# Products of constants on TensorE at four places where it waits, in a fused attention, DeltaNet and ConvGLU layer

## The chip, the cores and the metric

The kernel runs on the 8 cores of one Trainium2 chip (trn2). Every core runs the same program on other rows of the sequence and never talks to another core. The time of a run is that of its slowest core, in device microseconds (us); smaller is better.

## What is computed

One decoder layer for a sequence of 1024 positions and a width of 1024, in float32. Cut to what matters:

```python
h = x + hybrid_mixer(rms_norm(x, norm1_w), ...)   # mixer, two branches on one input projection
#   A: softmax attention, 3 groups of 4 heads, windows (128,1), (512,4), (2048,16)
#   B: gated DeltaNet, 4 heads of 128: conv on q/k/v, chunked delta rule (a triangular
#      solve in each chunk, then a scan of the state over the chunks), gated output norm
#   y = sigmoid(gate_a) * (o_a @ w_pa) + sigmoid(gate_b) * (o_b @ w_pb);  mixer = y @ w_o
x = h + conv_glu_ffn(rms_norm(h, norm2_w), ...)   # up (1024 -> 2*2816), conv of 3, silu*val, down
return rms_norm(x, final_norm_w)
```

The result is (1, 1024, 1024). Each core writes 128 of the 1024 rows.

## The kernel before

Each core owns the last 128 positions of its (zero-padded) view of the sequence plus a halo of two, 130 columns in all. It computes keys, values and the DeltaNet state over all 1024 positions, and everything else for its own columns alone. The weights come as 130 jobs of 512 KB each, numbered `j`; SyncE (SP) issues their loads in one hand-written order, into a ring of five buffers (`w_raw`), later ten (`w_ext` too). A load waits until TensorE has finished the job that used the buffer before.

Every engine has its own hand-written program, and semaphores (`s_...`) order them. An instruction that waits holds back all that stands behind it on its engine. TensorE (PE) is the engine with the most work. Its program, in order:

- products of the keys and values (split in high and low parts) up to about 217 us;
- `n_front(c)` for c = 0..7 with `own_job(J_AQ + c)` between them, where `own_job(j)` is 8 products of 128x128 weights with 130 or 134 own columns (line 1451, by way of `own_product`). Then it waits for `s_dex` and `s_n` (VectorE's last `n_front`, line 1097, which stands behind `solve_rows(0)` in VectorE's program) and goes on with the decays (lines 1643, 1647);
- attention in five units u: `scores(u)` (1660, 1661), `probsT(u)` (transposes, 1685, 1687), one `own_job`, and `times_v(u)` (1712, 1724). `times_v` waits until VectorE and ScalarE have copied the transposed probabilities out of PSUM (VectorE line 1149);
- `kv_front(c)` (1768, 1773) with `own_job(J_4 + c // 2)`, then `own_job(J_4 + 4)`, the levels of the triangular inverse (1814 and on), and the scan over the chunks;
- `outputs(1)`, `own_job(J_E + 8)`, then a wait for `s_osq` (ScalarE line 912), the sums of squares (1959), and the branch products (`branch`, 1976), with the row that needs ScalarE's square root `orr` (914) between them (1986);
- the output projection, the transposes of h (2018), a wait for the normed h (`hn`, VectorE line 1403), then 44 jobs of the up projection and 22 of the down projection (2037).

SP's queue matters at one more place: after VectorE's second `solve_merge`, `solved_out(1)` issues 16 stores of small blocks (line 575), then one weight load, then SP waits for `s_pv` (all five `times_v` done) and `s_tst` (all stores landed), and issues four loads of 512 KB (line 599: `T`, `TT`) and, behind them in the same queue, the weights of `own_job(J_4 + 4)`. VectorE too waits for `s_tst` ahead of its part of `kv_front`.

`ident` and `ones` are 128x128 constants in SBUF. At the very start PE runs 16 products of `solT`, a tile that was set to zero, while it waits for the first loads (line 1497).

Of the kernel before, what the change touches and what calls it, by code (L numbers as in the profile page):

```python
# [23 lines left out]
P = 128  # L24
# [53 lines left out]
J_G2, J_KT, J_K, J_V, J_AK, J_AV, J_AQ, J_Q, J_Z, J_G = 0, 2, 4, 8, 12, 16, 22, 26, 30, 34  # L78
# [26 lines left out]
def split_no(j):  # L105

    return j - J_K if j < J_AQ else j - J_DN + J_AQ - J_K
# [29 lines left out]
def build_program():  # L137
# [20 lines left out]
    A = es.enter_context(nc.psum_tensor("A", [P, 4 * BANK], F32))  # L158
    B = es.enter_context(nc.psum_tensor("B", [P, 4 * BANK], F32))
# [48 lines left out]
    ident, ones, U, Ls = (cst[:, i, :] for i in range(4))  # L208
# [92 lines left out]
    s_ev = sem("job_psum_read")  # L301
# [55 lines left out]
    def bank(t, i):  # L357
        return t[:, i * BANK:(i + 1) * BANK]
# [4 lines left out]
    def wait_weights(eng, j):  # L363

        if split(j):
            eng.wait_ge(s_lod if on_dve(j) else s_lop, low_count(j))
        else:
            eng.wait_ge(raw_sem(j), raw_count(j))
# [52 lines left out]
    def own_room(j):  # L421

        return bank(A, 2 + j % 2 if attention_own(j) else j % 4)

    def own_ring(j):

        return j - 1 if J_Z <= j < J_4 + 4 else j - 3

    def q2_rooms(k):
        t, first = ((B, 0), (B, 2), (A, 0), (A, 2))[k % 4]  # L430
        return t, first
# [1010 lines left out]
    def _(pe):  # L1442
        mm = nc.tensor.matmul
# [5 lines left out]
        def own_product(j, out, k, x, first, last):  # L1449

            return mm(out, raws[raw_slot(j)][:, k * P:(k + 1) * P], x, start=first, stop=last)  # L1451
# [32 lines left out]
            ins.then_inc(s_kss, 1)  # L1484

        def group2_query(p):

            wait_weights(pe, J_G2 + p)
            for k in range(KT):  # L1490
                ins = own_product(J_G2 + p, bank(A, p)[:, 0:OWN], k, xow[:, k, XO - OWN:XO], k == 0, k == KT - 1)
            ins.then_inc(s_job, 1)
# [16 lines left out]
        for k in range(KT):  # L1509
            if k >= 4:  # L1510
                pe.wait_ge(s_q2a if k % 2 else s_q2d, k // 2 - 1)
            t, i = q2_rooms(k)
# [47 lines left out]
        for i in range(2):  # L1560
            mm(bank(B, 2 + i), ones, dg[:, i * 4:(i + 1) * 4, :].rearrange("p c t -> p (c t)"), start=True,
               stop=True).then_inc(s_rps, 1)
# [9 lines left out]
        for j in range(J_K + 2, J_AV):  # L1572
# [3 lines left out]
            if j == J_K + 2:  # L1576
# [3 lines left out]
                for c in range(NC):  # L1580
                    ins = mm(B[:, 2 * BANK + c * 2 * NH:2 * BANK + (c + 1) * 2 * NH], bap[:, c * P:(c + 1) * P],
                             fold, start=True, stop=True)
# [8 lines left out]
        for j in range(J_AV, J_AQ, 2):  # L1591
# [3 lines left out]
            n = split_no(j) % R_HI  # L1595
# [10 lines left out]
        def own_job(j):  # L1606
            wait_weights(pe, j)
            if j == J_AQ:
                pe.wait_ge(s_xo, 1)
                pe.wait_ge(s_ev, J_AQ)  # L1610
            else:
                pe.wait_ge(s_ev, own_ring(j))
            if j == J_4:
                pe.wait_ge(s_scev, UNITS)
            t = slice(0 if J_Q <= j < J_Z else XO - OWN, XO)
            out = own_room(j)[:, 0:t.stop - t.start]
            for k in range(KT):
                ins = own_product(j, out, k, xow[:, k, t], k == 0, k == KT - 1)
            ins.then_inc(s_job, 1)

        def n_front(c):

            if c >= 2:
                pe.wait_ge(s_dex, c - 1)
            pe.wait_ge(s_gls, c + 1)
            mm(n_room(c, 0), U, gls[:, c % 2].rearrange("p h c -> p (h c)"), start=True, stop=True).then_inc(s_gd, 1)
            if c >= 2:
                pe.wait_ge(s_n, c - 1)
            t = slice(c * P, (c + 1) * P)
            for h in range(NH):  # L1630
                ins = mm(heads(n_room(c, 1))[:, h, :], kT[:, h, t], kT[:, h, t], start=True, stop=True)
            ins.then_inc(s_kk, 1)

        pe.wait_ge(s_ev, J_AV + 4)
        for c in range(NC):
            n_front(c)
            own_job(J_AQ + c)
        pe.wait_ge(s_dex, NC)
        pe.wait_ge(s_n, NC)
        for i, c in enumerate((NC - 2, NC - 1)):  # L1640
            n, (cols, _) = (HALO, P)[i], own_cols(c)
            for h in range(NH):
                ins = mm(heads(bank(B, 2 * i)[:, 0:NH * n], n)[:, h, :], gls[:, c % 2, h, :], U[:, cols], start=True,
                         stop=True)
# [4 lines left out]
        def scores(u):  # L1649

            if u >= 2:
                pe.wait_ge(s_scev, u - 1)
            room = score_room(u)
            for gi, at, n in ((1, GAP, KN[1] // RES), (0, SC0 + (0 if u else GAP0), K0 if u else KHALO)):
                for t in range(4):
                    p, rest = t // 2, t % 2
                    res = u - 1 if u else RES - HALO + rest
                    key0 = res * n if gi else HALO if u else 0
                    w = qs[:, gi, p, u - 1, rest * QR:(rest + 1) * QR] if u else qh[:, gi, p, rest, :]
                    mm(room[t * QR:(t + 1) * QR, at:at + n], w, keys_of(gi, p, key0, n), start=True, stop=True)  # L1660
            mm(room[:, SC2:SC0], perm if u else ident, sc2[:, u, :], start=True, stop=True).then_inc(s_sc, 1)
# [28 lines left out]
        def times_v(u):  # L1690

            pe.wait_ge(s_pta, u + 1)
            pe.wait_ge(s_ptd, u + 1)
            if u == 0:
                pe.wait_ge(s_v2, 80)
                pe.wait_ge(s_v1, 80)
            if u:
                pe.wait_ge(s_oev, max(1, u - 1))
            pt = PT[u % 2]

            every, lower, upper = slice(0, P), slice(0, DH), slice(DH, P)

            def step(block, rows, w, e, first=False, last=False):

                for p in range(2):
                    for hh in range(2):
                        d = slice(hh * DH, (hh + 1) * DH)
                        v = V[rows, block, p * P + hh * DH:p * P + (hh + 1) * DH]
                        row = (2 * p + hh) * QR if u else (2 * p + e) * QR + hh
                        width = QR if u else 1  # L1710
                        out = bank(B, 2 + (u + e) % 2)[d, p * width:(p + 1) * width]
                        ins = mm(out, v, w[rows, row:row + width], start=first and p == 0, stop=last,  # L1712
                                 skip_group_check=True)
                return ins

            def step2(b):

                for p in range(2):
                    for hh in range(2):
                        d = slice(hh * DH, (hh + 1) * DH)  # L1720
                        v = V[:, V_AT[2] + 2 * (u - 1) + b, p * P + hh * DH:p * P + (hh + 1) * DH]
                        at_q = p * QR + 2 * b * QI
                        row = (2 * p + hh) * QR + 2 * b * QI
                        mm(bank(B, 2 + u % 2)[d, at_q:at_q + 2 * QI], v, pt2[:, u % 2, row:row + 2 * QI], start=False,
                           stop=False, skip_group_check=True)

            for e in range(1 if u else HALO):
                res = u - 1 if u else RES - HALO + e
                for b in range(2):
                    step(V_AT[0] + b + (1 if u else 0), every, pt[:, b], e, first=b == 0)  # L1730
                if u:
                    for b in range(2):
                        step2(b)
                else:
                    step(V_AT[2] + 2 * res + 1, every, pt2[:, 2], e)
                v1, at1 = V_AT[1] + 3 * (res // 2), 2 if u else 2 + 2 * e
                if res % 2:
                    step(v1 + 1, upper, pt[:, at1], e)
                    ins = step(v1 + 2, every, pt[:, at1 + 1], e, last=True)
                else:  # L1740
                    step(v1, every, pt[:, at1], e)
                    ins = step(v1 + 1, lower, pt[:, at1 + 1], e, last=True)
            ins.then_inc(s_pv, 1)
# [6 lines left out]
        for u in range(UNITS):  # L1750
            probsT(u)
            if u + 2 < UNITS:
                scores(u + 2)
            own_job(J_Z + 1 + u)
            times_v(u)

        def kv_front(c):
# [196 lines left out]
        own_job(J_E + 7)  # L1954
        outputs(1)
        own_job(J_E + 8)
        pe.wait_ge(s_osq, 1)
        for h in range(NH):
            ins = mm(bank(B, 2)[h * 32:(h + 1) * 32, 0:OWN], ones[:, 0:32], osq[:, h * OWN:(h + 1) * OWN], start=True,
                     stop=True)  # L1960
# [24 lines left out]
        for h in range(NH):  # L1985
            ins = mm(bank(B, h // 2)[:, h % 2 * OWN:(h % 2 + 1) * OWN], bc(ident[:, h * 32:h * 32 + 1], [P, P]), orr[:],
                     start=True, stop=True)
# [29 lines left out]
        for m in range(KT):  # L2017
            ins = nc.tensor.transpose(B[:, 2 * BANK + m * P:2 * BANK + (m + 1) * P], hT[:, m, HALO:OWN], ident)
        ins.then_inc(s_htp, 1)
        for t in range(FT):  # L2020
            for i in range(2):
                j = J_UP + 2 * t + i
                wait_weights(pe, j)
                if 2 * t + i >= 4:
                    pe.wait_ge(s_t2, 2 * t + i - 3)
                for k in range(KT):
                    if j == J_UP:
                        pe.wait_ge(s_hn, k + 1)
                    ins = own_product(j, up_room(t, i), k, hn[:, k, :], k == 0, k == KT - 1)
                ins.then_inc(s_job, 1)  # L2030
        for k in range(FT):
# [3 lines left out]
            for n, (x, w) in enumerate(((gh, w_hi), (gl, w_hi), (gh, w_lo))):  # L2035
                for i in range(2):
                    ins = mm(bank(B, i), x[:, k, :], w[:, split_no(j) % R_HI, i * BANK:(i + 1) * BANK], start=k == 0 and n == 0,  # L2037
                             stop=k == FT - 1 and n == 2)
# [111 lines left out]
```

## Time and profile before

| | |
|---|---|
| median of the runs | 575.95 us (575.68 to 576.23, 2 runs) |
| the profiled execution's own time | 558.49 us |
| span of its slowest core (core 6) | 556.9 us |
| spans of the eight cores | 551.9 to 556.9 us |
| busy time of PE / VectorE / ScalarE / GpSimd | 522.4 / 277.1 / 184.8 / 69.1 us |
| share of PE in the chain that ended last | 85% |

A float32 product of 128 rows appears as two MATMUL and two LDWEIGHTS (PEld) instructions. In a timeline the duration of a group reaches to the modelled end of its last instruction, so groups overlap a little; in the chain of waits they do not.

### The profile page before, as it was taken

Reading aid. Unit: us, or ns where it says so; the run is one execution under the profiler, and the core shown is the slowest. Engines: PE = TensorE matmul, PEld = TensorE weight load, DVE = VectorE, ACT = ScalarE, POOL = GpSimd, SP = SyncE. Lnnn points to the kernel's source line nnn. Section 1 sums busy time; section 2 is a strip of 40 time slices with the busy share of each in tenths; the row PEclk is TensorE's granted clock in tenths of the full one; section 3 lists DMA queues with packets and bytes.
Section 4 is the critical chain, followed back from the end, with each engine's and each line's share of the span. In section 5 each row is a group of like instructions: output and inputs, shape, how many; then the busy total and the mean of one; then the engine's idle time right before and its main releaser. Section 6 shows DMA issues by size and latency. Waiting matters only on the chain.

```text
span 556.9 us, 12383 instructions; the slowest of 8 cores (551.9 to 556.9 us)
## 1 busy us (share of the span) xinstructions
PE 522.4 (94%) x4773; PEld 472.5 (85%) x4773; DVE 277.1 (50%) x544; ACT 184.8 (33%) x319; POOL 69.1 (12%) x53
## 2 busy tenths in 40 slices
PE   7799999999999999978979999999799899999994
PEld 7578588888899999865868889999799899999883
DVE  1791074654532103564672766375252455556894
ACT  1781255353230101112110813422201233335772
POOL 1130411113562132210000010000000000000000
PEclk9899998999999999997697999999979999999998
DMA  7980611211233056643133920037648799999981
GB/s 208 320 272 1 183 44 39 75 39 39 75 82 110 2 172 187 166 161 94 44 91 64 285 91 5 12 105 230 240 136 267 225 282 296 289 300 288 297 294 38
DMA packets 42329, 85.57 MB, mean 154 GB/s; under 512 B 15904, under 2 KB 23328, under 8 KB 42272
## 3 DMA queue, kind: packets, MB, share of 16 engines
q1 hardware_dynamic: 42272, 84.79, 50.2%
q8 instruction: 39, 0.64, 0.5%
q14 instruction: 18, 0.15, 0.1%
HBM read 79.53 MB, written 5.24 MB: 152 GB/s over the span
## 4 chain that ended last, share of the span: by engine, by line
PE 85%; DVE 5%; DMA 4%; issue 3%; ACT 2%; SPq 0%; DVEq 0%; POOLq 0%; ACTq 0%
PE A L1451 24%; PE A L1456 7%; PE A L1457 7%; PE A L1458 7%; PE B L2037 5%; DMA w_raw<-wt 4%; PE A L1976 2%; PE A L1601 2%; PE A L1602 2%; PE A L1603 2%; PE B L1482 2%; PE A L1827 1%; PE B L1894 1%; PE B L1712 1%; PE A L1814 1%
## 5 line engine op out<-in xcount | busy, mean ns | idle before, releaser
L1456 PE MATMUL A<-xh,w_hi 128*128 128x512 f32 (+2 forms) x176 | 67.1, 381 | 1.0 <-DVE xl L984 1.0
L1457 PE MATMUL A<-xl,w_hi 128*128 128x512 f32 (+2 forms) x176 | 65.6, 373 | 0.0
L1458 PE MATMUL A<-xh,w_lo 128*128 128x512 f32 (+2 forms) x176 | 65.4, 372 | 0.0
L1451 PE MATMUL A<-xow,w_raw 128*128 128x130 f32 (+1 forms) x480 | 62.2, 284 | 2.1 <-DMA w_raw<-wt 2.1
L1451 PEld LDWEIGHTS A<-xow,w_raw 128*128 128x128 f32 x480 | 59.3, 200 | 2.5 <-issue 2.5
L381 POOL TENSOR_TENSOR w_lo<-w_raw,w_hi 128x1024 fp32r<-128x1024 f32 x18 | 43.9, 2449 | 123.0 <-ACT w_hi L707 123.0
L1041 DVE SCALAR_TENSOR_TENSOR cs<-pr,prm,cs 128x1024 f32<-128x1024 f32 x24 | 35.3, 1471 | 26.5 <-ACT cs L775 24.8
L1451 PE MATMUL A<-hn,w_ext 128*128 128x130 f32 x384 | 44.0, 275 | 1.7 <-DVE hn L1403 1.7
L1451 PEld LDWEIGHTS A<-hn,w_ext 128*128 128x128 f32 x384 | 43.5, 190 | 1.9 <-issue 1.9
L1456 PEld LDWEIGHTS A<-xh,w_hi 128*128 128x128 f32 x176 | 33.8, 192 | 7.8 <-issue 2.8
L707 ACT ACTIVATE w_hi<-w_raw 128x1024 fp32r<-128x1024 f32 x28 | 29.1, 1054 | 33.5 <-PE A L1603 22.9
L1458 PEld LDWEIGHTS A<-xh,w_lo 128*128 128x128 f32 x176 | 33.8, 192 | 5.5
L1457 PEld LDWEIGHTS A<-xl,w_hi 128*128 128x128 f32 x176 | 33.8, 192 | 4.8
L1451 PE MATMUL A<-hn,w_raw 128*128 128x130 f32 x320 | 36.5, 274 | 0.0
L1451 PEld LDWEIGHTS A<-hn,w_raw 128*128 128x128 f32 x320 | 36.1, 190 | 0.0
L933 ACT ACTIVATE cv<-A,prm 128x128 f32<-128x128 f32 x44 | 20.1, 456 | 45.6 <-PE A L1451 44.6
L1415 DVE SCALAR_TENSOR_TENSOR cv<-A,prm,cv 128x128 f32<-128x128 f32 x44 | 15.4, 350 | 29.5 <-ACT cv L933 29.5
L644 POOL TENSOR_TENSOR frs<-fms,mhalf 128x1 f32<-128x1 f32 x1 | 0.5, 548 | 227.7 <-DVE fms L1434 227.7
L1601 PE MATMUL A<-w_hi,xh 128*128 128x256 f32 x88 | 25.0, 284 | 0.7 <-DVE KTt L1075 0.7
L1602 PE MATMUL A<-w_hi,xl 128*128 128x256 f32 x88 | 24.9, 283 | 0.0
L1603 PE MATMUL A<-w_lo,xh 128*128 128x256 f32 x88 | 24.9, 283 | 0.0
L1035 DVE TENSOR_TENSOR pr<-A,rrow 128x1024 f32<-128x1024 f32 x8 | 9.8, 1224 | 17.2 <-PE A L1458 9.2
(305 smaller groups left out, 994.7 us busy)
## 6 DMA issues: line engine op xcount, KB each, us to landing
w_raw<-wt SPq DMA_DIRECT2D x94, 512.0 KB, 5.5
w_ext<-wt SPq DMA_DIRECT2D x36, 512.0 KB, 5.8
xraw<-xT SPq DMA_DIRECT2D x8, 512.0 KB, 15.0
t_d<-solT SPq DMA_DIRECT2D x4, 512.0 KB, 8.8
V<-v_d SPq DMA_DIRECT2D x6, 256.0 KB, 4.9
v_d<-V SPq DMA_DIRECT2D x1, 1024.0 KB, 7.0
T<-t_d SPq DMA_DIRECT2D x2, 512.0 KB, 7.5
TT<-t_d SPq DMA_DIRECT2D x2, 512.0 KB, 10.0
```

What stands on the lines that cost most here:

```text
L381: ops.tensor_tensor(w_lo[:, n, :], raws[raw_slot(j)], w_hi[:, n, :].bitcast(F32), ALU.subtract).then_inc(s_lod if on_dve(j) else s_lop, 1)
L707: nc.scalar.activation(w_hi[:, n % R_HI, :], raws[raw_slot(j)], ACT.Copy).then_inc(s_hi, 1)
L933: nc.scalar.activation(cv[:, t % 2, i, :], up_room(t, i)[:, HALO:OWN], ACT.Identity, bias=pc(PR_FB + i * FT + t), scale=pc(w)).then_inc(s_ ...
L1041: nc.vector.scalar_tensor_tensor(cs[:, n % 2, :], pr[:, n % 2, 4 - d:4 - d + S], pc(PR_CW + (CONV - 1 - d) * 3 * NH + tile), cs[:, n % 2, ...
L1451: return mm(out, raws[raw_slot(j)][:, k * P:(k + 1) * P], x, start=first, stop=last)
L1456: mm(out, wh, high, start=first, stop=False)
L1457: mm(out, wh, low_, start=False, stop=False)
L1458: return mm(out, wl, high, start=False, stop=last)
L1601: mm(out, xh[:, k, t], wh, start=k == 0, stop=False)
L1602: mm(out, xl[:, k, t], wh, start=False, stop=False)
L1603: ins = mm(out, xh[:, k, t], wl, start=False, stop=k == KT - 1)
L2037: ins = mm(bank(B, i), x[:, k, :], w[:, split_no(j) % R_HI, i * BANK:(i + 1) * BANK], start=k == 0 and n == 0, stop=k == FT - 1 and n == 2)
```

## The change

A new helper `spin(room, n)` issues n products of `ident` and `ones`, 128 columns each, into a PSUM room that nobody reads at that time. It is called at four places of PE's program: 14 products ahead of the wait for `s_dex` and `s_n`, with one added wait for `s_ev`; 14 ahead of `times_v(3)`; 14 ahead of the wait for `s_osq`; 7 ahead of the up projection.

```diff
+        def spin(room, n):
+            for i in range(n):
+                mm(room[:, 0:P], ident, ones, start=True, stop=True)
+
@@ ahead of the decays
             n_front(c)
             own_job(J_AQ + c)
+        pe.wait_ge(s_ev, J_Z - 2)
+        spin(bank(A, 2), 14)
         pe.wait_ge(s_dex, NC)
         pe.wait_ge(s_n, NC)
@@ in the loop over the attention units
             own_job(J_Z + 1 + u)
+            if u == 3:
+                spin(bank(A, 1), 14)
             times_v(u)
@@ ahead of the output norm of the DeltaNet
         own_job(J_E + 8)
+        spin(bank(B, 3), 14)
         pe.wait_ge(s_osq, 1)
@@ ahead of the up projection
         ins.then_inc(s_htp, 1)
+        spin(bank(B, 1), 7)
         for t in range(FT):
```

## Rows read from the trace of the kernel before

**Rows 1.** The page: granted clock in 40 equal slices, tenths.

```profile
PEclk9899998999999999997697999999979999999998
```

**Rows 2.** Span and mean granted clock, slowest core.

```profile
core 6: 556.9 us, clock 0.960
```

**Rows 3.** Waits of PE, core 6: total us, times, longest us.

```profile
PE B L1712 <- DVE pt L1149: 4.1, 2, 3.5
PE B L1643 <- DVE N L1097: 3.5, 1, 3.5
PE B L1959 <- ACT osq L912: 3.4, 1, 3.4
PE A L1451 <- DMA w_raw<-wt: 2.1, 2, 1.6
PE A L1451 <- DVE hn L1403: 1.7, 1, 1.7
```

**Rows 4.** Stretches, core 6: us, PE, PEld, DVE, ACT, POOL, clock, DMA, GB/s.

```profile
246.10:249.40 3.30, 0.00 (x0) 0.00 (x0) 2.54 (x11) 0.00 (x0) 0.00 (x0) 1.00 0.00 0
249.60:256.30 6.70, 6.70 (x36) 4.76 (x36) 0.92 (x3) 1.95 (x5) 0.00 (x0) 0.50 0.47 93
...
266.70:269.90 3.20, 3.20 (x75) 3.05 (x74) 1.62 (x5) 0.81 (x2) 0.00 (x0) 1.00 0.15 33
270.10:276.80 6.70, 6.70 (x49) 4.78 (x50) 4.99 (x10) 0.60 (x1) 0.00 (x0) 0.50 0.15 54
277.00:289.50 12.50, 11.89 (x170) 9.78 (x168) 8.65 (x31) 2.83 (x6) 0.00 (x0) 1.00 0.45 106
289.70:293.00 3.30, 0.00 (x0) 0.00 (x0) 2.94 (x7) 0.00 (x0) 0.00 (x0) 1.00 0.00 0
294.00:300.60 6.60, 6.60 (x44) 5.26 (x43) 0.71 (x3) 0.60 (x1) 0.00 (x0) 0.50 0.25 29
...
400.40:403.10 2.70, 0.00 (x0) 0.00 (x0) 0.96 (x2) 2.21 (x4) 0.00 (x0) 1.00 0.57 174
403.20:409.90 6.70, 6.11 (x33) 5.75 (x34) 2.71 (x7) 0.76 (x2) 0.00 (x0) 0.50 0.26 90
```

**Rows 5.** The same around the wait for the normed h, core 0.

```profile
434.70:436.20 1.50, 0.00 (x0) 0.00 (x0) 0.91 (x3) 0.31 (x1) 0.00 (x0) 0.91 0.86 303
436.40:439.60 3.20, 3.20 (x16) 3.20 (x17) 1.64 (x7) 0.00 (x0) 0.00 (x0) 0.54 0.39 155
```

**Rows 6.** Chain of waits around the first gap: start us, us, what.

```profile
239.72 0.89 PE B L1631 x8
...
251.74 1.91 PE B L1643 x8
253.64 1.71 PE B L1647 x2
```

**Rows 7.** SP, core 6: stores (line 575), loads of T, weights behind them.

```profile
L575 SPq DMA_DIRECT2D t_d<-solTb x8: 447/448/450, 297.6 to 301.1; - x8
DMA to landing us min/median/max: 1.6/1.7/3.0
303.06 0.34 SPq L599 DMA_DIRECT2D T<-t_d  x1
w_raw<-wt SPq DMA_DIRECT2D x1, 512.0 KB, 13.4
```

**Rows 8.** Timelines of PE and ACT, third gap, core 6.

```profile
403.79 0.66 PE L1959 MATMUL B<-osq,cst 128*32 128x130 f32 x8 [3.43 <-ACT osq L912]
406.10 0.31 ACT L914 ACTIVATE orr<-oms 128x130 f32<-128x130 f32 x1 [2.46 <-DVE oms L1370]
408.01 1.94 PE L1986 MATMUL B<-orr,cst 128*128 128x130 f32 x8
```

**Rows 9.** Timeline of PE, start of the program, core 6.

```profile
1.57 6.48 PE L1497 MATMUL A<-solT 128*128 128x128 f32 x32 [1.57 <-POOL solT L647]
9.65 2.02 PE L1451 MATMUL A<-xow,w_raw 128*128 128x130 f32 x16 [1.59 <-DMA w_raw<-wt]
```

## The prediction

> **What bounds the kernel now.** I read four views, in this order. The page shows PE busy nearly throughout, so at first sight there is nothing to win; but its line of granted clock has slices at 6 and 7 tenths [rows 1], and the mean on the slowest core is 0.96 [rows 2]. The reader should stop there: a busy PE at half clock does half the work. The list of PE's waits then shows few long ones, and four of them stand right ahead of the four places of the diff: 3.5 us for `s_n`, 3.5 us for the copied probabilities, 3.4 us for `osq`, 1.7 us for `hn` [rows 3]. The stretches put the two together [rows 4]: PE idle from 246.1 to 249.4 and then 6.7 us at 0.50; idle from 289.7 to 293.0 and then 6.6 us at 0.50; idle from 400.4 to 403.1 and then 6.7 us at 0.50. During each idle stretch itself the clock still shows 1.00, and while it is at 0.50 PE is busy, so it is PE that is slow, not the engines around it. After the fourth gap core 6 shows no fall, but core 0 does: 3.2 us at about 0.5 right behind it [rows 5]. Core 0 had paid less at the third gap, so I take the two places together as costing the cores about the same.
>
> So each gap is paid twice, once as the wait and once as slow work behind it. The wait itself stays: it is another engine's work. What can be won is the second payment.
>
> **What the products cost.** One product is 128x128 weights by 128 columns. Its nearest row is line 1631, of that shape: 8 instructions, four products, in 0.89 us of the chain at full clock [rows 6], 0.223 us each. Fourteen take 14 x 0.223 = 3.12 us and seven take 1.56 us. The gaps are 3.45, 3.49, 3.43 and 1.69 us (the rows give them rounded [rows 3]), so each burst ends 0.1 to 0.4 us ahead of the release, if it starts when PE falls idle and at full clock. Before each gap the clock is full, so I take 0.223. The upper bound is the price at half clock: line 1643 of the same shape, 1.91 us for four products [rows 6], 0.48 us each, 6.7 us for fourteen. From 0.246 us a product (3.45 / 14) a burst makes what is behind it late. The added wait for `s_ev` costs nothing: the read that it names stands in VectorE's program two units ahead of the one that PE waits for next.
>
> Each product also loads its weights. The price of 0.223 us has these loads in it, and behind the fourth gap PE and PEld are both busy for all of the same 3.20 us [rows 5]: loads run beside products. The Trainium skill, page "TensorE: Matmul & The Clock Gate", Part 3, "What overlaps and what doesn't", says that a weight load overlaps a running matmul only where the row groups differ; our products use all rows, so by that rule the bursts would overrun their gaps and the sum would be that of the last rival below, against 6 us won by the rows. The trace does not agree with it here.
>
> **Do products of constants hold the clock?** The program has a case of it: 16 products of a zeroed tile at the start take 6.48 us, 0.41 us each on average, that is mostly at half speed; 1.59 us of idling later the first weight job takes 2.02 us for eight products, 0.25 us each, full speed [rows 9]. So products of zeros did raise the clock. I take it that `ident` by `ones` holds it.
>
> The same page, Part 1, "What's actually happening", says that the throttled state is the default and that activity of PE releases it; the start of the trace agrees.
>
> **Place by place, on core 6.**
>
> First gap. From about 249.5 to 256.3 PE works at half clock [rows 4]: line 1647 takes 1.71 us and line 1643 1.91 us [rows 6], against 0.89 us for the equal shape at full clock. At full clock the 6.8 us become 3.4. Behind them VectorE takes the scores, having been idle, and the chain goes on through VectorE and PE in turn, so nearly all of it arrives: -3.3 us. SP's stores, which start when VectorE has solved, move with it.
>
> Second gap. The 6.6 us at half clock would shrink by 3.3 us, up to the end of `times_v(4)`. But the next step is SP's: it issues T at 303.06. The last of its 16 stores is issued at 301.1 and lands at least 1.6 us later [rows 7], 302.7. PE early by 3.3 us thus lets T go only 0 to 0.4 us earlier. Behind the four T loads the weights of `own_job(J_4 + 4)` take 13.4 us to land [rows 7], and PE waited for exactly these, 2.1 - 1.6 = 0.5 us [rows 3]. So on core 6 the gain ends in a longer wait for that load: 0.5 us becomes 2 to 3.5, and this new gap has no burst in it. It can lower the clock itself; then the eight products behind it cost 1.8 us more. On other cores the load lands earlier and VectorE's wait for the stores is the limit, some 2 us of gain. Bounds: -2.1 to +2.0; I take 0, since core 6 is the slowest.
>
> Third gap. Work from 403.79 to 409.95 at half clock, 6.16 us, would be 3.08 at full. But `orr` limits it: it ends at 406.41, 1.96 us after line 1959 has ended (404.45) [rows 8]; with line 1959 at about 0.45 us, line 1986 can start at about 406.35 instead of 408.0, and takes about half of its 1.94 us, ending near 407.3 instead of 409.95. That is 2.7 us earlier. Behind it the branch products follow VectorE with small waits already, at full clock: -2.7 us.
>
> Fourth gap. Core 6 had no fall there: 0. Core 0 wins about 1.2 to 1.6 us, having less to win at the third. A burst of 1.56 us in 1.69 us leaves little room; an overrun would cost 0.1 to 0.2 us.
>
> Two further falls in the attention stage stay: the 6.7 us from 270.1 follow 3.2 us with PE busy on 75 instructions, most with one column [rows 4]; nothing is put there.
>
> **Sum.** 558.49 - 3.3 + 0 - 2.7 = 552.5 us for the profiled execution (its span is 556.9, with 1.6 us around it). The median of the runs, 575.95 us, stands 17.5 us above it. Nothing in the change bears on that difference, so I carry the 6.0 us over: 570.0 us, a ratio of 0.990.
>
> **Rivals.**
>
> *The second gap pays too.* If SP's stores and the weights land sooner on the slowest core, its 2 us arrive, and with the fourth gap's share the gain is 8 to 9 us: 567.5. For it: the other cores have slack in that load. Against: core 6 waited for it.
>
> *The clock falls again just behind a burst.* Line 1643 begins with products of two columns and `times_v` has narrow ones; 266.7 to 269.9 shows a fall at a busy PE [rows 4]. One such fall gives back 1.7 to 3.4 us, or the new gap ahead of `own_job(J_4 + 4)` does: 573. Against: from 277 to 289.5 narrow products of 32 columns and short waits went by at 1.00 [rows 4].
>
> *Constants do not hold it.* Then the bursts lie in idle time and change nothing: 576. Against: the zeros at the start [rows 9].
>
> *The bursts overrun (slower).* At 0.48 us a product, 6.7 us stand in gaps of 3.45: +3.2 us at the first and third, about +3 at the second (SP waits for `times_v`), 7 x 0.48 - 1.69 = +1.7 at the fourth; with no gain, 587. It decides from 0.246 us a product. Against: the clock is full when each burst starts. The skill's rule on weight loads, named above, would give this case too.
>
> **Chances.** Forecast 0.56 (own range 568.3 to 571.7); the second gap pays 0.15; another fall 0.17; constants do nothing 0.08; overrun 0.02; a better pattern of falls in attention too, near 564, 0.02. The range from 566.5 to 574.0 holds the first three, about nine in ten of what I can name, and with the runs' own spread eight. About 2% is what a measurement of this kernel can tell from no change. 2% faster needs 11.5 us, more than all rows at the four places hold together with the second gap paid: 0.04. 2% slower (587.5) is the overrun at its worst, with the clock falling besides: 0.02. Within 2%: 0.94.
>
> **What would show it.** Granted clock 1.00 in the 6.7 us behind the first and third gap, with line 1643 (128 columns) at 0.9 us instead of 1.9 for four products, and waits for `s_n` and `osq` of 0.1 to 0.4 us. Bursts of 3.1 us. T issued within 0.4 us of the last store's landing, PE's wait for `w_raw` ahead of `own_job(J_4 + 4)` at 2 to 3.5 us on the slow cores, perhaps with 0.50 behind it. No 0.50 behind the fourth gap on any core. Wrong would be: 0.50 right behind a burst, bursts longer than their gaps, or a slowest core whose end does not follow its PE.

## The result, and the profile after

The changed kernel takes 552.47 us (median of 11 runs, 550.63 to 571.88). Against comparable runs of the kernel before it stands at a ratio of 0.9902, with a 95% interval of 0.9872 to 0.9931: about 1% less. Runs of either kernel in which some cores show a lower clock and a longer span than the others are left out of the ratio (the 571.88 is one, and one of the kernel before at 576.28 us, where two cores took 572.0 and 574.8 us at a mean clock of 0.925 and 0.921 and the other six no more than 556.2 us at 0.964 to 0.975); without them the kernel before takes 555.96 to 560.58 us.

The profiled execution of the changed kernel takes 551.06 us, against 558.49. On the page each digit stands for some 14 us. The granted clock has lost its 6 and its two 7 between 250 and 306 us, and the 7 from 404 to 418 us [rows 1]; the 7 at 82 to 96 us is new, but lies in work far ahead of the change:

```profile
PEclk8989997999999999999889999999999999999998
```

The slowest core is now core 2, not core 6 [rows 2]:

```profile
core 2: 549.5 us, clock 0.978
```

Its waits (PE; total us, times, longest us) answer to [rows 3]. The waits for `N` and `osq` have gone from 3.5 and 3.4 us to 0.3 each, and that for `hn` is no longer among PE's waits here:

```profile
PE A L1451 <- DMA w_raw<-wt: 3.0, 2, 2.6
...
PE B L1720 <- DVE pt L1149: 1.3, 1, 1.3
...
PE B L1778 <- ACT KD L823: 1.2, 1, 1.2
...
PE B L1651 <- DVE N L1097: 0.3, 1, 0.3
PE B L1970 <- ACT osq L912: 0.3, 1, 0.3
```

The stretches of core 2 (us, PE, PEld, DVE, ACT, POOL, clock, DMA, GB/s) answer to [rows 4]. The stretches from 247.80, 287.40 and 395.10 are the bursts at the first, second and third gap; the stretch behind each is the one that stood at 0.50 before:

```profile
247.80:250.90 3.10, 3.10 (x30) 3.08 (x28) 2.31 (x9) 0.00 (x0) 0.00 (x0) 1.00 0.00 0
251.40:256.50 5.10, 5.09 (x56) 3.63 (x56) 1.67 (x7) 1.95 (x5) 0.00 (x0) 1.00 0.33 32
...
265.80:269.10 3.30, 3.30 (x71) 2.73 (x73) 1.78 (x4) 0.31 (x3) 0.00 (x0) 1.00 0.47 164
269.50:272.50 3.00, 3.00 (x18) 2.22 (x11) 2.67 (x6) 0.18 (x1) 0.00 (x0) 0.50 0.00 0
282.90:286.20 3.30, 3.30 (x21) 2.52 (x18) 2.32 (x6) 1.41 (x3) 0.00 (x0) 0.50 0.84 221
287.40:290.50 3.10, 3.10 (x30) 3.09 (x28) 1.96 (x6) 0.00 (x0) 0.00 (x0) 1.00 0.09 13
290.60:297.20 6.60, 6.60 (x119) 5.68 (x120) 1.00 (x4) 0.60 (x1) 0.00 (x0) 1.00 0.30 35
...
395.10:398.20 3.10, 3.10 (x30) 3.08 (x28) 0.96 (x2) 2.43 (x4) 0.00 (x0) 1.00 0.54 174
398.70:405.40 6.70, 6.47 (x60) 6.11 (x61) 4.29 (x13) 0.31 (x1) 0.00 (x0) 1.00 0.35 134
```

The reader should see the work per time: 119 matmul instructions in the 6.6 us behind the second burst, where [rows 4] had 44 in the same time. The two stretches at 0.50 shown here (269.5 and 282.9) lie in the attention stage, ahead of the second burst, where nothing was put.

The same view of core 0 around the fourth gap (burst, then the stretch behind it) answers to [rows 5]; 0.54 has become 1.00:

```profile
427.10:428.60 1.50, 1.50 (x16) 1.50 (x14) 0.91 (x2) 0.31 (x1) 0.00 (x0) 1.00 0.96 344
428.90:432.10 3.20, 3.18 (x26) 3.20 (x27) 1.93 (x8) 0.46 (x1) 0.00 (x0) 1.00 0.37 150
```

PE's timeline on core 2 (start us, us, line, operation, out and in, [idle before, releaser]) shows the bursts as line 1491 and what follows. At the first gap the four 128-column products (x8) that took 2.05 us in this view of the kernel before (1.91 in the chain [rows 6]) take 1.14. Behind the bursts of 14 (x28) at the first and third gap 0.3 us of idle time is left; at the second, on this core, none is:

```profile
247.78 3.29 PE L1491 MATMUL A<-cst 128*128 128x128 f32 x28
251.41 1.02 PE L1651 MATMUL B<-cst,gls 128*128 128x2 f32 x8 [0.34 <-DVE N L1097]
...
252.51 1.14 PE L1651 MATMUL B<-cst,gls 128*128 128x128 f32 x8
...
287.40 3.29 PE L1491 MATMUL A<-cst 128*128 128x128 f32 x28
290.62 0.66 PE L1720 MATMUL B<-PT,V 128*64 128x32 f32 x16
...
395.08 3.29 PE L1491 MATMUL B<-cst 128*128 128x128 f32 x28
398.67 0.43 PE L1970 MATMUL B<-osq,cst 128*32 128x130 f32 x8 [0.30 <-ACT osq L912]
...
401.31 1.13 PE L1997 MATMUL B<-orr,cst 128*128 128x130 f32 x8 [0.23 <-ACT orr L914]
```

Where the time went is seen best from stage to stage. This table is worked out from the start times of the named instructions in each trace; every figure is the median over the eight cores, in us, so a row need not sum to its last column. `own_job(J_Z)` is the first weight job behind the decays, and the rows below the second are the experiments of the next section.

| kernel | start to decays | first gap: decays to `own_job(J_Z)` | attention, to `times_v(3)` | second gap: `times_v(3)` to `own_job(J_4+4)` | to line of `osq` | third gap: to transposes of h | rest, fourth gap in it | span |
|---|---|---|---|---|---|---|---|---|
| before | 248.02 | 8.36 | 35.21 | 25.13 | 84.90 | 31.63 | 121.51 | 554.59 |
| after | 247.70 | 5.15 | 36.12 | 23.20 | 84.71 | 30.53 | 120.25 | 547.54 |
| first burst alone | 247.41 | 5.15 | 35.20 | 25.33 | 84.88 | 31.67 | 120.28 | 551.27 |
| second alone | 247.67 | 8.31 | 34.31 | 23.04 | 84.90 | 31.67 | 120.20 | 550.54 |
| third and fourth | 247.73 | 8.31 | 32.96 | 25.10 | 84.80 | 30.57 | 120.22 | 550.37 |
| half bursts | 247.80 | 8.32 | 35.33 | 24.69 | 84.71 | 30.48 | 120.23 | 552.08 |
| third doubled | 248.90 | 5.15 | 35.28 | 23.60 | 87.49 | 30.64 | 120.19 | 551.23 |
| stores split | 247.25 | 5.15 | 34.95 | 22.12 | 84.72 | 30.57 | 120.19 | 544.87 |
| fifth burst | 247.27 | 5.15 | 33.79 | 22.57 | 84.55 | 30.48 | 120.19 | 544.15 |
| both | 246.72 | 5.15 | 33.04 | 22.12 | 84.55 | 30.48 | 120.38 | 543.07 |
| fifth burst, timed | 247.12 | 5.15 | 34.08 | 22.18 | 84.58 | 30.48 | 120.22 | 544.29 |

From before to after: -3.2 at the first gap, -1.9 at the second, -1.1 at the third, -1.3 in the rest; attention +0.9, the two other stages -0.5. The slowest core went from 556.94 to 549.53, 7.4 us.

### The profile page after: what moved, and what is told of

Its sections match the earlier page's. It is cut to its first block, busy times and chain, and to the rows that moved or that the text cites. A ratio compares the mean times of both kernels' runs of the same rounds, so it can differ in the third digit from the quotient of the medians.

```text
span 549.5 us, 12580 instructions; the slowest of 8 cores (543.6 to 549.5 us)
## 1 busy us (share of the span) xinstructions
PE 523.9 (95%) x4871; PEld 476.3 (87%) x4871; DVE 276.4 (50%) x544; ACT 184.6 (34%) x319; POOL 69.1 (13%) x53
## 4 chain that ended last, share of the span: by engine, by line
PE 82%; DVE 6%; DMA 4%; issue 3%; ACT 2%; SPq 2%; DVEq 0%; POOLq 0%; ACTq 0%
PE A L1451 24%; PE A L1456 7%; PE A L1457 7%; PE A L1458 7%; PE B L2049 6%; DMA w_raw<-wt 4%; PE A L1987 2%; PE A L1607 2%; PE A L1609 2%; PE A L1608 2%; PE B L1482 1%; PE A L1837 1%; PE B L1904 1%; PE A L1824 1%; PE B L1909 1%
```

## The experiments

**One place at a time.** Three kernels keep only some of the bursts: the first; the second; the third and fourth.

```diff
@@ first_alone: taken out of the changed kernel
-            if u == 3:
-                spin(bank(A, 1), 14)
...
-        spin(bank(B, 3), 14)
...
-        spin(bank(B, 1), 7)
@@ second_alone: likewise the first, third and fourth; third_fourth: the first and second
```

> Only the burst ahead of the decays. If each burst takes away its own fall alone: the stretch from the first decay product (line 1643 before) to the next own_job takes 5.15 us on every core, as after the change, against 8.36 before; granted clock 1.00 in it; the stretches behind the second and third gap stay as before (9.6 us for the last two times_v, 31.6 us from line 1959 to the transposes of h), so the slowest core is about 3.2 us faster than before. If the first gap is no use alone, because the attention stage behind it is paced by VectorE, the start of times_v(3) stays where it was and the gain is 0 to 1 us.

> Only the burst ahead of times_v(3). Forecast's theory: the last two units of attention take 6.6 us instead of 9.6, but SP waits for its stores, T is issued 0 to 0.4 us earlier and the weights behind it bound the rest: from times_v(3) to own_job(J_4 + 4) about 25.0 us (before 25.2, median of the cores). Rival theory: VectorE's wait for the stores lets some 2 us through: 23.0 us, as after the change with all bursts. The rest as before.

> Only the bursts ahead of the wait for osq and ahead of the up projection. If the two places pay together: 30.5 us from line 1959 to the transposes of h (before 31.6, core 6 32.9) and 117.5 us from the up projection to the end (before 118.8, core 6 117.5): 2.4 us on every core, and everything ahead of it as before. If one of the two is idle weight, one of the two stretches stays at its value of before.

One run each, beside a run of the kernel before at 559.47 us: 557.97, 558.04 and 556.14 us. The slowest cores do not show the 3.2 us that was expected of the first burst (556.41 us in first_alone, 556.94 in before): core 6 of first_alone still fell for 6.8 us behind the second and the third gap and waited 2.5 us ahead of `own_job(J_4 + 4)`. The table is the better measure. Of the stages with a gap, only the one with a burst in it moved in each kernel: 8.36 to 5.15 at the first (on all eight cores alike), 25.13 to 23.04 at the second, 31.63 to 30.57 at the third. So the effect is local and each burst works without the others. The 23.04 us of second_alone decide for its rival theory, that the second gap pays. Over all traces of this document, no core with a full burst at one of the first three gaps fell behind it (0 of 56 at each), and every core with no burst there did (24 of 24 at each).

The last stage is less clean: before shows a fall behind the fourth gap on seven of eight cores, first_alone on three, second_alone on one, with the same code there, and in the last two the stage takes 120.28 and 120.20 us without a burst. So it is not shown how much of the 1.3 us is the fourth burst's; what the traces show is that behind it no core stood at 0.50 (0 of 56, against 11 of 24 without it).

In two of the kernels a new fall stood near the one that I had feared in front of `own_job(J_4+4)`. Core 2 of second_alone, stretches:

```profile
298.60:304.20 5.60, 5.60 (x54) 5.41 (x50) 0.27 (x1) 0.00 (x0) 0.00 (x0) 1.00 0.22 24
304.30:308.10 3.80, 0.00 (x0) 0.00 (x0) 2.18 (x5) 1.14 (x4) 0.00 (x0) 0.79 0.48 140
308.20:313.20 5.00, 5.00 (x24) 5.00 (x25) 3.37 (x6) 4.97 (x13) 0.00 (x0) 0.50 0.91 237
```

PE idles 3.8 us and then works at 0.50. It waits for ScalarE's `KD`, and behind that stand VectorE and the stores. SP's timeline has the first eight stores in 6.05 us; VectorE's line 1227, the next behind its wait for the stores (what it waited for, us, times), shows that wait; the chain has the landing:

```profile
291.37 6.05 SPq L575 DMA_DIRECT2D t_d<-solb  x8
```

```profile
  DMA t_d<-solTb: 6.8, 1
```

```profile
300.89 4.87 DMA t_d<-solTb
```

The other such core of that kernel is core 3. In first_alone core 6 stood at 0.50 from 317.1 to 320.5, there for weights. Neither shows on any core of after.

**Half as many products.**

```diff
-        spin(bank(A, 2), 14)
+        spin(bank(A, 2), 7)
...
-                spin(bank(A, 1), 14)
+                spin(bank(A, 1), 7)
...
-        spin(bank(B, 3), 14)
+        spin(bank(B, 3), 7)
...
-        spin(bank(B, 1), 7)
+        spin(bank(B, 1), 4)
```

> All four bursts at half length: 7, 7, 7 and 4 products, so that PE idles about 2 us more at the first three places. If any work of PE in a gap holds the clock, the stretches behind the gaps stay at 5.15, 6.6, 30.5 and 117.5 us and the time is that after the change. If a burst has to fill most of its gap, the clock falls again behind the first three gaps on some or all cores, and these stretches go back to 8.4, 9.6 and 31.6 us there.

555.17 us in one run. Seven products (1.56 us) leave about 1.9 us of idle time in each of the first three gaps (at the second 0.4 on two cores, where the gap was short). That was enough for a fall on some cores and not on others: behind the first gap on six of eight, behind the second on four, behind the third on three; behind the fourth (four products) on none. Core 0, stretches right behind the first and second burst:

```profile
247.20:254.00 6.80, 6.80 (x37) 4.76 (x37) 0.98 (x4) 1.95 (x5) 0.00 (x0) 0.51 0.45 86
291.70:298.40 6.70, 6.70 (x46) 5.36 (x44) 0.71 (x3) 0.60 (x1) 0.00 (x0) 0.50 0.26 31
```

So products of constants act by filling the gap, and with the gap half filled the outcome differs from core to core. The stage behind the first gap took 5.15 us on the two cores that kept their clock, 8.3 to 8.4 on five and 6.80 on one.

**Twice as many at the third.** This measures the price of a product that nothing covers.

```diff
-        spin(bank(B, 3), 14)
+        spin(bank(B, 3), 28)
```

> The changed kernel with 28 products instead of 14 ahead of the wait for osq. Price of a product 0.223 us: the burst takes 6.24 us, ends 2.8 us behind the release, and line 1959 starts that much later on every core, with no wait of PE ahead of it; from the end of own_job(J_E + 8) to the start of line 1959 6.3 us instead of 3.5; the whole 2.8 us slower. If bursts could be hidden further, or products of constants were cheaper than real ones, the delay would be smaller.

554.08 us in one run. PE's timeline on core 0 shows no wait left behind the burst:

```profile
393.99 6.42 PE L1491 MATMUL B<-cst 128*128 128x128 f32 x56
400.34 0.43 PE L1970 MATMUL B<-osq,cst 128*32 128x130 f32 x8
```

The stage up to this line grew from 84.71 to 87.49, +2.78 us. That is, to 0.04 us, the added 3.12 us less the 0.30 us of idle time that the burst of 14 had left: an uncovered product costs its 0.223 us in full. With 0.30 us left, two more products (0.45 us) would already make what follows late, as an estimate.

**What bounds the second gap.** Half of the 16 stores move from SP's queue to ScalarE's.

```diff
@@ SP, solved_out
+                if hf and i:
+                    continue
                 for b in range(NBLK):
...
@@ ScalarE, loop over the attention units, behind probs(u + 2)
+            if u == 3:
+                act.wait_ge(s_tst, 4 * 16)
+                act.wait_ge(s_solT, 2)
+                for b in range(NBLK):
+                    r = slice(b * HC * NH, (b + 1) * HC * NH)
+                    act.dma_start(small_block(1, 1, b), solT[1][r]...).then_inc(s_tst, 16)
```

> The changed kernel, with the last 8 of the 16 block stores of the second half issued by ScalarE between its copies of the fourth and fifth unit instead of by SP. Theory that these stores now bound the stage behind the second gap: SP's 16 stores of 0.45 us each become 8 and 8 beside each other, all land about 3.5 us earlier, T is issued as soon as PE has ended times_v(4) (0.4 us behind it instead of 3.2), and own_job(J_4 + 4) starts 2.5 to 3 us earlier: 0.5% faster than the changed kernel. If the weights behind T bound the stage instead, T moves but own_job(J_4 + 4) does not, PE's wait for w_raw grows to 3 us, and the time is that after the change.

The stage fell from 23.20 to 22.12 us, 3.0 below before, which is all that the second gap's work gains at full clock (9.60 to 6.61, from the start of `times_v(3)` to the start of the last product of `times_v(4)`). T now goes 0.37 us behind that product on every core, and not 3.16 (median; before 0.40). The expectation of 2.5 to 3 us for `own_job(J_4 + 4)` and of 0.5% was missed: T gained 2.8 us, the stage 1.1, since PE's own work is the limit now. On core 2 PE is busy for 14.43 of the 15.20 us from 294.2, just behind `times_v(4)`, up to `own_job(J_4 + 4)`. SP's timeline of after on core 2, with the wait in it from the last store's issue to T, and the chain's line for the landing:

```profile
289.00 3.78 SPq L575 DMA_DIRECT2D t_d<-solb  x8
292.83 3.88 SPq L575 DMA_DIRECT2D t_d<-solTb  x8
...
300.31 0.34 SPq L599 DMA_DIRECT2D T<-t_d  x1
```

```profile
296.26 3.98 DMA t_d<-solTb
```

And with the stores split, core 2, SP and then ScalarE's queue, side by side in time:

```profile
286.80 3.79 SPq L577 DMA_DIRECT2D t_d<-solb  x8
...
294.31 0.34 SPq L601 DMA_DIRECT2D T<-t_d  x1
```

```profile
286.80 3.90 ACTq L871 DMA_DIRECT2D t_d<-solTb  x8
```

So in the changed kernel the stores hold this stage back, by 1.1 us in this execution, and by 0.1 to 1.5 in the others of the table with a full second burst and the stores on SP (22.18 to 23.60 us). The weights, which stand behind the stores in the same queue, were waited for on three cores of after, for 0.3 to 0.5 us. The kernel's ratio to before is 0.9883 (0.9849 to 0.9917), too near 0.9902 for the runs to tell the two apart.

**A fifth burst**, ahead of the attention loop, alone and with the split stores.

```diff
+        spin(bank(A, 3), 7)
         for u in range(UNITS):
             probsT(u)
```

> The changed kernel with a fifth burst of 7 products ahead of the first probsT, where PE waits 1.8 us for VectorE's probabilities. If that wait sets off the first of the two remaining falls in attention, that fall (3.4 or 6.8 us at 0.50) is gone on most cores, and the stretch from own_job(J_Z) to times_v(3) takes 33 to 35 us instead of 34.1 to 36.9 (median 36.1). If the narrow products of times_v(0) set it off, both falls stay and the stretch stays at 36.

> Both of these: stores split between SP and ScalarE, and the fifth burst. If the two theories hold, the gains add: about 2.5 us from the split and 1 to 2 us from the burst, 0.6 to 0.8% faster than the changed kernel, 1.6 to 1.8% faster than the kernel before. If either is bound elsewhere, only the other's share shows.

fifth_burst took 548.31 us in one run; split_fifth has a ratio of 0.9835 to before (0.9793 to 0.9876), with runs of 547.82 to 549.38 us. Core 3 of split_fifth, stretches from the burst on:

```profile
252.10:253.60 1.50, 1.50 (x16) 1.50 (x14) 1.29 (x4) 0.53 (x1) 0.00 (x0) 1.00 0.34 36
254.00:257.00 3.00, 2.96 (x30) 1.90 (x31) 2.43 (x8) 0.60 (x1) 0.00 (x0) 1.00 0.53 201
261.80:265.00 3.20, 3.20 (x23) 1.31 (x22) 2.89 (x4) 0.60 (x1) 0.00 (x0) 0.50 0.00 0
265.20:278.00 12.80, 11.31 (x165) 9.28 (x165) 8.82 (x34) 2.23 (x5) 0.00 (x0) 1.00 0.36 61
```

From the first gap to 260 us no core of either kernel falls any more, where seven of eight cores of after do; at least one fall on each core stays behind that, as here at 261.8, where PE had been busy for all of the 3.3 us ahead, on 85 instructions, most with one column. The attention stage takes 33.04 us as the median instead of 36.12. Over the table it takes 34.95 to 36.12 with the first burst and no fifth, and 33.04 to 34.08 with both. But third_fourth, which has no burst there, shows 32.96 with before's code, so part of these 3 us may be the luck of one execution. split_fifth took less time than either kernel in the runs compared; its interval just touches that of the changed kernel (0.9876 and 0.9872), and the two were not run side by side.

> The changed kernel with the fifth burst alone, timed. The split of the stores moved T but shortened the way from times_v(4) to own_job(J_4 + 4) by only 0.9 us (median of the cores), the fifth burst shortened attention by 2.3 us. If the slowest core follows these medians, this kernel stands at 0.985 to 0.986 of the kernel before, between the changed kernel (0.990) and the one with both (0.9835). If the split is what made the pair faster, it stays at 0.990.

This was meant to time the fifth burst by itself, with the same edit. It is inconclusive: of four runs (549.51 to 622.11 us) two, 550.89 and 549.51 us, can be compared, with one of before, 560.58. In its profile the attention stage took 34.08 us as the median, again with no fall from the first gap to 260 us. On five of its cores the second burst overran, by 1.3 to 2.9 us behind the copies that `times_v(3)` waits for: a fall ahead of it had delayed PE, so that little of the gap was left. An overrun lengthens the attention column of the table and shortens the next.

## Why the prediction was right or wrong

The time, 552.47 us, lies 17.5 us below the forecast of 570.0. **The step that failed** is the one that carries the gain over to the median: "Nothing in the change bears on that difference, so I carry the 6.0 us over". It treated the 17.5 us between the profiled execution and the median as part of the kernel's own time. The runs show that it is not: of the ten runs of the kernel before beside the result, five took 575.68 to 580.13 us and five 555.96 to 560.08, and the changed kernel's median stands 1.4 us above its profiled execution (552.47 and 551.06). The two runs behind 575.95 have no spans on record, so that they took so long in the way of the 576.28 us above is argued, not shown. The spans of 551.9 to 556.9 us for all cores, shown ahead, had the sign of it: 556.9 us of traced work and 1.6 us around it do not make 575.95, so the gain had to be taken from an execution that makes it.

The sum ahead of that step, 558.49 - 6.0 = 552.5 us, is the one that the runs met, and the ratio of 0.990 with it: 0.9902 is about 5.5 us of 557.5 (3.8 to 7.1 by the interval). In part this is luck. The sum was made for core 6, where the first three places gave 3.25 + 3.12 + 2.45 = 8.8 us and not 6.0; but the slowest core of after is core 2, which started the decays 3.5 us later than in before (251.41 against 247.92), with 0.34 us of idle time ahead of them, so not through the burst.

Term by term, on the traces:

- *First gap, -3.3:* right; 8.36 to 5.15, -3.2 us, on all cores. No 0.50 behind it.
- *Second gap, 0:* mis-sized; it was -1.9 as the median (25.13 to 23.20), and -3.1 on core 6 itself (25.80 to 22.68), outside the bounds of -2.1 to +2.0. The order was as forecast, SP's stores holding T back, but the weights behind T did not take the place of the gain. PE waited 0.36 us for them on core 2, and 0.5 at most on the others, not 2 to 3.5:

```profile
302.33 11.30 DMA w_raw<-wt
```

```profile
313.88 2.02 PE L1451 MATMUL A<-xow,w_raw 128*128 128x130 f32 x16 [0.36 <-DMA w_raw<-wt]
```

  The load landed in 11.3 us instead of the 13.4 of [rows 7]. Those 13.4 were the longest of the eight cores of before (9.3 to 13.4), and the sum took them as fixed; in after it is 10.4 to 11.6 us, on core 6 10.4. after_split adds that the stage shrinks by all 3.0 us once the stores are early, so the weights do not bound it down to 22.1 us. The rival "the second gap pays too" described this place rightly.
- *Third gap, -2.7 with fourth 0 on core 6, and less at the third with 1.2 to 1.6 at the fourth on the others:* -1.1 and -1.3 as medians over the cores, 2.4 together; on core 6 32.93 to 30.48, -2.45 at the third alone, and nothing at the fourth. The split between the two places depends on the core, as the prediction took it from core 0. That the 1.3 are the fourth burst's is not shown, as said above.
- *Price of a product, 0.223:* right. Fourteen take 3.1 us (burst at 395.1) and a product beyond the gap costs as much (long_third). The length of the second gap was not right for every core: it is 3.5 us on six cores of before, but 1.9 and 2.0 on cores 1 and 4, where a fall just ahead of it had delayed PE. So it was on core 2 of after (the fall at 282.9), and there the burst overran, which the prediction had named as a sign of being wrong. VectorE's timeline has the copies that `times_v(3)` waits for:

```profile
288.84 0.44 DVE L1149 COPY pt<-B 64x64 f32<-64x64 f32 x2
```

  They end at 289.28 us, and `times_v(3)` starts behind the burst at 290.62, 1.3 us later. That was hidden, since the stores landed only at 300.24 (296.26 + 3.98). On the other seven cores of after 0.4 us of idle time was left.
- *Constants hold the clock:* right, by 1.00 behind every burst of after on all cores, and by the falls that came back where half of the products were left.
- *Attention:* not in the sum. It shows +0.9 us, but the same code took 35.21 us in before, 34.31 in second_alone and 32.96 in third_fourth without the first burst, and 35.20 in first_alone, 35.28 in long_third and 34.95 in after_split with it (medians), as the falls in it lie elsewhere from execution to execution. Whether any of the 0.9 us is the change's stays open.

The four places sum to 3.2 + 1.9 + 2.4 = 7.5 us, against 7.4 from the slowest core of before to that of after and 7.05 in the median span; 1.5 us more than the 6.0 of the forecast. The second gap gave 1.9 us that the forecast had at nothing, and the other places 0.4 less.

The Trainium skill, page "TensorE: Matmul & The Clock Gate", Part 3, "What overlaps and what doesn't", has a weight load overlap a running product only where the row groups differ. The runs disagree for this kernel: 28 loads and 28 products of full arrays in 3.12 us, with PE busy for 3.10 and PEld for 3.08 of the same 3.10 us. The Trainium skill, same page, Part 1, "What's actually happening", has activity of PE release the throttle. The bursts agree with it: 1.00 behind every full one, 1.00 or 0.50 behind half of one.

## What to carry to other kernels

Read the granted clock behind each long wait of PE, not only the wait: here it was worth nearly as much again (3.2 us behind a wait of 3.45), and products that nobody reads got it back, free as long as they ended ahead of the release. Fill the gap nearly to its end, since half of a burst helps on some cores only; but take the gap from all cores, since a product too many costs its full price where nothing else hides it. And before a sum is set against a median, ask whether the profiled spans of all cores can make that median at all; if they can't, forecast from the execution that was profiled.

## What was not expected of the hardware

- The same idle time of about 1.9 us (half bursts) cost 3.2 us behind it on five of eight cores at the first gap, 1.65 on one and nothing on two, in one execution of one program.
- The clock fell at a busy PE: 71 instructions in 3.3 us at 1.00, most with one column, and then 0.50 (265.8 to 272.5 on core 2 of after). Every core of every kernel here has at least one fall in the attention stage, at places that move by some us.
- Issuing a store of a small block took SP about 0.47 us (3.78 / 8) and on core 2 of second_alone once 2.73 us; landing took 1.7 us at the median in before (at most 3.0 [rows 7]), and 4.87 us for the last store there. The chain has the slow issue:

```profile
293.21 2.73 SPq L575
```
